# The prompts cores' opening in another order, in a two-layer diffusion trunk on eight cores

### Which function is being tuned?

```python
def adaln_in(x, g, mod):
    shift, scale, gate = jnp.split(mod[:, None, :], 3, axis=-1)
    return rms_norm(x, g) * (1 + scale) + shift, gate

def hyena_filters(length, w1, b1, freq, w2, b2, w3):
    ...
    hid = jnp.sin(fr * (z @ w1 + b1))
    hid = jnp.sin(fr * (hid @ w2 + b2))
    filt = (hid @ w3).reshape(length, HY_ORDER, 2, HY_CH)
    window = jnp.exp(-t * deltas[None, :])
    return filt * window[:, None, None, :]

def bidir_long_conv(z, k_fwd, k_bwd, skip):
    kc = jnp.concatenate([k_fwd, jnp.zeros_like(k_fwd[:1]), k_bwd[:0:-1]], axis=0)
    spec = jnp.fft.rfft(z, n=2 * length, axis=1) * jnp.fft.rfft(kc, axis=0)[None]
    y = jnp.fft.irfft(spec, n=2 * length, axis=1)[:, :length]
    return y + z * skip

lam = jnp.exp(jnp.sum(lq1 * lk1)) - jnp.exp(jnp.sum(lq2 * lk2)) + lam_init
hp, gate_p = adaln_in(xp, norm_g[layer], silu(c_ctx) @ w_mod[layer] + b_mod[layer])
```

### What was edited?

FRONT for prompts is reordered: the first three filter steps come ahead of the first tokens and the first modulation block. The skip row is split by GpSimd into three bf16 rows whose sum is the f32 row, and three bf16 one-row matmuls take the place of the f32 one. ScalarE casts the spectrum tiles in place of VectorE. The setup loads come in another order (identity, vecB, filter inputs, then vecA), the forward transform table follows token tile 0 rather than 3, and the lambda work is split: its sums, its exponential and its final operations are placed apart, the last at the end of VectorE's opening. On VectorE the copy of transposed tiles comes one step of FRONT later.

```diff
--- before.py
+++ after.py
@@ -345,8 +345,10 @@
                 fa, fb = RV(49664, [2, 512], BF16), RV(55808, [2, 512], BF16)
-                FRONT = [("S", 0), ("M", 0), ("S", 1), ("X", 0), ("S", 2), ("X", 2), ("S", 3), ("M", 1), ("X", 4), ("S", 4),
-                         ("X", 6), ("S", 5), ("M", 2), ("M", 3), ("H", 0)]
+                FRONT = [("S", 0), ("S", 1), ("S", 2), ("X", 0), ("M", 0), ("S", 3), ("X", 2), ("S", 4), ("X", 4), ("M", 1),
+                         ("S", 5), ("X", 6), ("M", 2), ("M", 3), ("H", 0)]
+                skip3 = ybuf[0:1, 0:3, :]
+                skip_r = ybuf[0:1, 4:6, :].rearrange("p a b -> p (a b)").bitcast(F32)
                 Yp = RV(24576, [4, 4 * 512], BF16).rearrange("p r (s c) -> p r s c", s=4)
@@ -651,10 +653,10 @@
                     pe.wait_ge("ld_id", "f")
+                    pe.wait_ge("ld_vb", "all")
+                    te.transpose(pb[3][:, 0:128], vrow[1][:], ident_f[:]).then_inc(*done("set_pe", "vB"))
                     pe.wait_ge("ld_va", "all")
                     te.transpose(pb[2][:, 0:128], vrow[0][:], ident_f[:]).then_inc(*done("set_pe", "vA"))
-                    pe.wait_ge("ld_vb", "all")
-                    te.transpose(pb[3][:, 0:128], vrow[1][:], ident_f[:]).then_inc(*done("set_pe", "vB"))
                     bank_free[2] = [("set_dve", "vA")]
@@ -802,7 +804,7 @@
                         pe.wait_ge("filt_dve", ("fab", o))
-                        pe.wait_ge("ld_skip", "all")
+                        pe.wait_ge("skip_pool", "lo")
                         pe.wait_ge("set_dve", "ones")
@@ -812,9 +814,11 @@
                             if r % 2 == 0:
-                                mm = te.matmul(pb[b], ones_f[0:1, :], skiprow[:, o, :], start=False, stop=True)
+                                for i in range(3):
+                                    mm = te.matmul(pb[b], ones_b[0:1, :], skip3[:, i, o * 512:(o + 1) * 512],
+                                                   start=False, stop=(i == 2))
                             mm.then_inc(*done("filt_pe", ("k", o, r)))
-                            bank_free[b] = [("filt_dve", ("k", o, r))]
+                            bank_free[b] = [("filt_act", ("k", o, r))]
@@ -1213,8 +1217,8 @@
                     filt("S")
+                    front_s()
                     lam()
-                    front_s()
                 else:
@@ -1331,6 +1335,18 @@
                     first_fill(f)
+                if role == "prompts":
+                    for blk in range(4):
+                        fill(d_evin, blk * 256)
+                    flat = skiprow.rearrange("p o c -> p (o c)")
+                    pool.wait_ge("ld_skip", "all")
+                    gp.tensor_scalar(skip3[:, 0, :], flat, 1.0, None, ALU.mult).then_inc(*done("skip_pool", "hi"))
+                    pool.wait_ge("skip_pool", "hi")
+                    gp.tensor_tensor(skip_r, flat, skip3[:, 0, :], ALU.subtract).then_inc(*done("skip_pool", "r"))
+                    pool.wait_ge("skip_pool", "r")
+                    gp.tensor_scalar(skip3[:, 1, :], skip_r, 1.0, None, ALU.mult).then_inc(*done("skip_pool", "mid"))
+                    pool.wait_ge("skip_pool", "mid")
+                    gp.tensor_tensor(skip3[:, 2, :], skip_r, skip3[:, 1, :], ALU.subtract).then_inc(*done("skip_pool", "lo"))
                 for l in range(2):
@@ -1340,7 +1356,8 @@
                                     ends(pool, ("P", 0, "att"), ("P", 0, "wout"))
-                                fill(d_evin, blk * 256)
+                                if g != "P" or blk >= 4:
+                                    fill(d_evin, blk * 256)
                                 if g == "S" and blk % 2 == 1:
@@ -1393,13 +1410,13 @@
                 def setup():
-                    sy.dma_start(out=vrow[0][:], in_=d_vecA).then_inc(*done("ld_va", "all", 16))
                     sy.dma_start(out=ident_f[:], in_=d_identf).then_inc(*done("ld_id", "f", 16))
                     sy.dma_start(out=vrow[1][:], in_=d_vecB).then_inc(*done("ld_vb", "all", 16))
+                    for t, d in ((zp[0:33, 0:LS if role == "latents" else LP], d_zpos["S" if role == "latents" else "P"]),
+                                 (w1s[:], d_w1), (w2s[:], d_w2)):
+                        sy.dma_start(out=t, in_=d).then_inc(*done("ld_hy", "all", 16))
+                    sy.dma_start(out=vrow[0][:], in_=d_vecA).then_inc(*done("ld_va", "all", 16))
                     sy.dma_start(out=lamrow[:], in_=d_lam).then_inc(*done("ld_lam", "all", 16))
-                    for t, d in ((w1s[:], d_w1), (w2s[:], d_w2),
-                                 (zp[0:33, 0:LS if role == "latents" else LP], d_zpos["S" if role == "latents" else "P"])):
-                        sy.dma_start(out=t, in_=d).then_inc(*done("ld_hy", "all", 16))
                     if role == "latents":
@@ -1419,10 +1436,10 @@
                                 *done(f"ld_x{t}", g, 16))
-                            if g == "P" and t in (3, 7):
-                                for dst, src in (((FfP, d_FfP),) if t == 3 else ((FinvP, d_FinvP),)):
+                            if g == "P" and t in (0, 7):
+                                for dst, src in (((FfP, d_FfP),) if t == 0 else ((FinvP, d_FinvP),)):
                                     sy.dma_start(out=dst, in_=src).then_inc(
-                                        *done("ld_tab" if t == 3 else "ld_inv", "all", 16))
+                                        *done("ld_tab" if t == 0 else "ld_inv", "all", 16))
                     if role == "latents":
@@ -1506,6 +1523,8 @@
                     ac.activation(sc[:, :, 1], vA[:, 80:88], AF.Silu).then_inc(*done("set_act", "sc"))
+
+                def lam_exp():
                     act.wait_ge("set_dve", "lamsum")
@@ -1556,6 +1575,12 @@
                                         *done("filt_act", ("win", kt)))
+                                lam_exp()
+                        elif what == "S" and k in (3, 5):
+                            o = k // 2 - 1
+                            for r in range(4):
+                                act.wait_ge("filt_pe", ("k", o, r))
+                                ac.copy(Kspec[:, o, r, :], pb[4 + r]).then_inc(*done("filt_act", ("k", o, r)))
                         elif what == "T":
@@ -1868,10 +1894,13 @@
                     ve.memset(epsc[:], EPS).then_inc(*done("set_dve", "ones"))
+                    dve.wait_ge("set_pe", "vB")
+                    ve.tensor_copy(vB[:], pb[3][:, 0:128]).then_inc(*done("set_dve", "vB"))
                     dve.wait_ge("set_pe", "vA")
                     ve.tensor_copy(vA[:], pb[2][:, 0:128]).then_inc(*done("set_dve", "vA"))
-                    dve.wait_ge("set_pe", "vB")
-                    ve.tensor_copy(vB[:], pb[3][:, 0:128]).then_inc(*done("set_dve", "vB"))
+                    dve.wait_ge("set_dve", "vA")
+
+                def lam_sums():
                     dve.wait_ge("ld_lam", "all")
@@ -1879,6 +1908,8 @@
                     ve.reduce_sum(lamt[:, 1:2], lamrow[:, 128:192], AX.X).then_inc(*done("set_dve", "lamsum"))
+
+                def lam():
                     dve.wait_ge("set_act", "lamexp")
@@ -1887,8 +1918,6 @@
                                      ALU.mult).then_inc(*done("set_dve", "subg"))
-
-                def lam():
                     dve.wait_ge("set_pe", "lam")
@@ -1933,12 +1962,10 @@
                         ve.tensor_copy(hid2b[0:64, 0:1], hidB[:, 0:1]).then_inc(*done("filt_dve", "half"))
-                        lam()
+                        lam_sums()
                     raw = []
                     for what, k in FRONT:
-                        for t in raw:
-                            next_raw(g, 0, t)
-                        raw = []
+                        before, raw = raw, []
                         if what == "S":
@@ -1969,10 +1996,11 @@
                                         *done("filt_dve", ("K-", o, k)))
+                        for t in before:
+                            next_raw(g, 0, t)
                     if g == "S":
                         marks.note(((g, 0, "filt"), "dve"), "filt_dve")
-                    else:
-                        lam()
+                    lam()
@@ -2006,6 +2034,8 @@
                         sine_argument("P", k, 0, ("P", k - 1, 0) if k else None)
+                        if k == 1:
+                            lam_sums()
                         return
@@ -2016,8 +2046,10 @@
                         for kt in range(2):
-                            if (o, kt) != (0, 0):
-                                dve.wait_ge("filt_dve", ("fab", o) if kt else ("k", o - 1, 3))
+                            if kt:
+                                dve.wait_ge("filt_dve", ("fab", o))
+                            elif o:
+                                dve.wait_ge("filt_pe", ("k", o - 1, 3))
                             for d, f in ((0, f1), (1, f2)):
@@ -2029,16 +2061,13 @@
                         return
```

(7 more changed lines are left out.)

### What does the profiler show before the change?

One profiled execution on the slowest core, in us unless ns is written; L12 is line 12 of the kernel. 1 busy time (PEld: TensorE's weight loads), 2 busy tenths in 40 slices (PEclk: granted clock), 3 DMA queues, 4 the chain that ended last, 5 costly groups with the idle time before them and its releaser, 6 DMA issues.

```text
span 857.3 us, 14577 instructions; the slowest of 8 cores (811.1 to 857.3 us)
## 1 busy us (share of the span) xinstructions
PE 711.5 (83%) x4848; PEld 403.9 (47%) x4848; DVE 488.0 (57%) x952; ACT 433.5 (51%) x890; POOL 138.4 (16%) x108
## 2 busy tenths in 40 slices
PE   1379997798886988997797869899897989898883
PEld 0234443356634654443566535654644554563451
DVE  2565766953336885758824337953642663561574
ACT  2703577312246856553322366767745548944542
POOL 3000110111014321201110033301104321010000
PEclk9999999899987999999999978999999999999998
DMA  8992991759816006855739660028764005484012
GB/s 188 235 130 62 198 134 25 99 65 155 156 47 97 1 2 82 100 66 72 101 45 166 135 99 2 2 36 131 142 116 50 1 2 76 74 186 159 25 75 101
DMA packets 102363, 77.98 MB, mean 91 GB/s; under 512 B 3753, under 2 KB 97611, under 8 KB 102284
## 3 DMA queue, kind: packets, MB, share of 16 engines
q0 software_dynamic: 82240, 45.88, 42.1%
q1 hardware_dynamic: 20044, 31.10, 10.7%
HBM read 101.87 MB, written 20.97 MB: 143 GB/s over the span
## 4 chain that ended last, share of the span: by engine, by line
PE 56%; DVE 15%; ACT 12%; DMA 8%; issue 7%; DVEq 0%; ACTq 0%; POOLq 0%; POOL 0%; SPq 0%
PE pball L975 15%; PE pball L853 12%; PE pball L1194 10%; PE pball L1064 4%; DMA ndk<-sb_ring 3%; DVE sb_x L2511 3%; DMA ndv<-sb_ring 3%; ACT sb_region L1724 3%; PE pball L942 2%; ACT sb_region L1727 2%; PE pball L962 2%; DVE sb_region L2147 2%; PE pball L1096 2%; DMA sb_x<-w_mod 2%; ACT sb_region L1759 1%
## 5 line engine op out<-in xcount | busy, mean ns | idle before, releaser
L1796 ACT ACTIVATE sb_region<-pball 128x1024 bf16<-128x1024 f32 x64 | 63.7, 1020 | 43.9 <-PE pball L1096 43.8
L975 PE MATMUL pball<-sb_hT,sb_wbuf 128*128 128x512 bf16 x320 | 73.3, 386 | 1.5 <-DVE sb_gate_bc L2492 1.4
L975 PE MATMUL pball<-sb_region,sb_wbuf 128*128 128x512 bf16 x320 | 71.4, 379 | 0.0
L1787 ACT COPY sb_ring<-pball 128x256 f32<-128x256 f32 x80 | 29.4, 373 | 73.3 <-DMA ndv<-sb_ring 20.8
L1194 PE MATMUL pball<-sb_wide,sb_ybuf 128*128 128x256 bf16 (+1 forms) x256 | 48.5, 334 | 11.4 <-DVE sb_x L2511 10.2
L1706 ACT CAST sb_region<-pball 128x1024 bf16<-128x1024 f32 x32 | 30.8, 1019 | 40.1 <-DVE sb_hT L2163 10.7
L975 PEld LDWEIGHTS pball<-sb_hT,sb_wbuf 128*128 128x128 bf16 x320 | 31.6, 99 | 41.0 <-issue 5.3
L975 PEld LDWEIGHTS pball<-sb_region,sb_wbuf 128*128 128x128 bf16 x320 | 31.3, 98 | 37.1 <-issue 0.3
L2051 DVE SCALAR_TENSOR_TENSOR sb_region<-sb_region,sb_vA 128x1024 f32<-128x1024 f32 x24 | 30.8, 1285 | 30.7 <-ACT sb_region L1672 30.7
L1272 POOL DMA_DIRECT2D sb_wbuf<-ev_w_in x20 | 17.6, 882 | 189.1 <-PE pball L853 110.5
L1150 PE MATMUL pball<-sb_region 128*128 128x130 bf16 x512 | 39.7, 236 | 9.3 <-DVE sb_ring L2439 9.2
(11 more groups left out here) (206 smaller groups left out, 1541.7 us busy)
## 6 DMA issues: line engine op xcount, KB each, us to landing
sb_wbuf<-ev_w_in POOLq DMA_DIRECT2D x20, 512.0 KB, 8.0
sb_x<-xp SPq DMA_DIRECT2D x16, 512.0 KB, 8.1
y_p<-sb_x SPq DMA_DIRECT2D x16, 512.0 KB, 3.5
sb_wbuf<-od_w_in POOLq DMA_DIRECT2D x14, 512.0 KB, 7.2
sb_ring<-ev_w_in POOLq DMA_DIRECT2D x12, 512.0 KB, 8.6
sb_x<-w_mod POOLq DMA_DIRECT2D x4, 1024.0 KB, 33.1
sb_modw<-w_mod POOLq DMA_DIRECT2D x8, 512.0 KB, 6.1
sb_ring<-w_mod POOLq DMA_DIRECT2D x8, 512.0 KB, 6.2
```

Of the source, the lines that this page charges most:

```text
L975: mm = te.matmul(pb[b], wb[:, kc, c2 * 128:(c2 + 1) * 128], HT(*a.tag)[:, kc, tb * 512:(tb + 1) * 512], start=(kc == 0), stop=(kc == 7))
L1796: ac.activation(E[i % 8], pball[:, b * 512:(b + 2) * 512], AF.Exp, scale=a.scale).then_inc(*done("att_act", (a.tag, "E", i)))
```

### How fast was the old version?

| | us |
|---|---|
| median of 3 runs | 859.73 (858.42 to 863.61) |
| the profiled execution | 858.68 |
| its span on the slowest core (core 7, prompts) | 857.3 |
| spans of the prompts cores | 856.6, 857.2, 852.2, 857.3 |
| spans of the latents cores | 814.2, 816.3, 811.1, 812.8 |
| TensorE busy, core 7 | 711.5 (83%) |
| VectorE, ScalarE, GpSimd busy, core 7 | 488.0, 433.5, 138.4 |

### What did the forecast say?

The prompts cores' opening, a chain alternating TensorE, VectorE and ScalarE, delays conv; earlier spectrum steps and cheaper skip rows offset late squares and the lambda wait. Conv 1 us later: 859.7 + 1 = 860.7 us; predicted 860.5, range 856.0 to 864.5.

### Faster or slower?

The edit cost 1.1% of the run time.

The changed kernel took 870.41 us (median of 4 runs, 869.98 to 870.77) against 860.13 us of the kernel before on the same chip: a ratio of 1.0114, 95% interval 1.0082 to 1.0146. It is slower by 10 us, outside the range of the prediction.

A forecast was written before the change was run, and what follows sets the result against it.

The forecast's parts named there:

- conv's start sets most of the time, and only the prompts cores count: Prompts cores' opening: conv, mostly TensorE work, waits for shifted hT (71.98 us before); nothing behind its start changes.
- the squares behind the casts: ScalarE in the opening: squares of tiles 2, 3 and 6, 7 behind spectrum casts add about 5 us to the chain twice.
- the wait for lambda: End of the opening: lambda operations follow the shift, so conv starts about 3.9 us after it begins instead of 0.7.
- the lead that was to pay for both: Early opening: second sine step near 15.2 us instead of 18.7, first spectrum step near 32 instead of 40.7, 9 us ahead.
- the saving of the bf16 rows: Spectrum steps: skip row 1.3 us as three bf16 matmuls instead of 2.00, 1.5 us less per step, 3 us in all.
- the forecast for the start of the shift: End of the prompts opening: the shift into hT starts at 69.9 us instead of 71.3.
- two starts of conv: End of the opening: conv starts near 73.8 us, or near 71 at TensorE's higher clock; middle 1 us later than before.
- The higher rate: TensorE in the opening: if it runs the denser matmuls at its higher clock, conv starts near 71 us instead of 73.8.

### Why was the prediction wrong?

It forecast no change (860.5 us, at most 864.5) and the kernel became 10 us slower (870.41 against 860.13). What slowed the kernel is mainly what the prediction named: the squares of ScalarE standing behind its spectrum casts put conv's start 9.4 us back. The step that failed is another: it let the first spectrum step start near 32 us, without a term for GpSimd's new work on the skip row. That work stretched VectorE's operations in the two sine steps, the step started at 36.80, and the lead that was to pay for the squares was 3.7 us instead of 9. Smaller misses follow below.

**Right: conv's start sets most of the time, and only the prompts cores count.** Conv's first matmul, the first projection behind the opening, moved from 71.6 to 72.0 us to 79.5 to 80.3 us, 8.2 us in the mean, and 8.2 of the 10.3 us are that. The prediction let nothing change behind conv's start. In the profiles that stretch took 784.0 us before (mean of the four prompts cores) and 785.7 to 788.5 us in the changed kernel and the four variants of it. The cores of one profile differ among themselves by 3.8 to 9.2 us in this stretch, and no run isolates the difference; its cause stays open.

**Right, and the main cause of the slowdown: the squares behind the casts.** The prediction said that with ScalarE casting the spectrum tiles ahead of the squares of tiles 2, 3 and 6, 7, about 5 us enter the chain twice. With nothing but all eight squares put back ahead of the casts, the second taps started at 44.96 us instead of 49.76 and conv at 70.80 us instead of 80.21 (slowest cores), so it was about 4.7 us each time. The kernel took 862.50 us, ratio to the kernel before 1.0013 (0.9989 to 1.0036), 8 us less than the changed kernel, with the casts still on ScalarE. TensorE's wait between the first spectrum step and the next turns went from 3.42 us, and 1.02 us before the second turn, to none. ScalarE is off the chain as long as it runs ahead (before, its squares were done by 39 us, and the first spectrum step ended at 48.3); the casts, which wait for TensorE, made it take its turns in step with TensorE. That the casts would do no harm back on VectorE is likely from this, but not shown.

**Right: the wait for lambda.** The prediction gave 3.9 us from the start of the shift to conv's first matmul, where it had been 0.7. It was 3.87. With the lambda operations put back ahead of the shift, conv started at 76.6 to 77.2 us and the kernel took 867.74 us.

**Wrong: the lead that was to pay for both.** The prediction set the second sine matmul near 15.2 us and the first spectrum step near 32; they came at 19.19 and 36.80. Without GpSimd's operations on the skip row, and with the f32 skip matmul, they came at 15.62 and 32.20, and the kernel took 868.26 us. So 4.6 of the 4.8 us that were missing belong to GpSimd's work, and the rest of this step of the prediction held.

- GpSimd's split of the skip row has no term in the prediction, which prices only the matmuls. Its four operations (2.77, 2.11, 2.76 and 2.11 us) ran from 12.04 to 22.25 us, over both sine steps, and VectorE's operations between SBUF tiles took 0.91, 2.16, 1.20 and 1.30 us instead of 0.28, 0.28, 0.42 and 0.28: 4.3 us on the chain of core 5. On the other three prompts cores the stretch from the first filter matmul to the first taps grew by 3.6 to 4.3 us. The Trainium skill, page "SBUF — State Buffer", section "Who interferes with whom", says that GpSimd and VectorE share a pair of SBUF ports, that VectorE's copies and tensor-scalar operations in their two-port modes contend for it, and that the later one is blocked until the other ends; an operation of VectorE with two SBUF inputs contends too, with a GpSimd operation that reads SBUF. On core 5 three of the four agree: they end at 14.96, 17.22 and 22.39 us, within 0.15 us of the ends of GpSimd's operations (14.81, 17.07, 22.25), and the operation that reads PSUM kept its 0.53 us. The fourth, with two SBUF inputs, ended at 18.53, in the midst of a GpSimd operation that ran to 19.99; so it was slowed but not held to the end, if the GpSimd span is exact. Nor was every operation held: on core 7 a tensor_scalar at 14.10 us took its 0.28 us inside a GpSimd operation of 12.43 to 15.26. That GpSimd's work stretches these operations is shown; that it is by this rule throughout is not.
- The wait for vecA (a load of small vectors) cost little against the forecast. TensorE's transpose of vecA stands ahead of the first filter matmul, which began at 12.18 us (before: 11.04). What was lost there came back from ScalarE, which no longer loads a table between VectorE's last operation and the first sine (1.28 us before). Together they leave at most the 0.4 us between 15.62 and 15.2. But the wait is on the chain: in the kernel with squares and lambda ahead and the f32 skip row, vecA's transpose came some 2 us late on one core, and conv started there at 68.0 us instead of 65.8 to 66.6. Issued at 5.0 to 5.2 us each time, the load let the transpose start anywhere from 11.4 to 13.8 us. No run moves the transpose out of the way.

**Mis-sized: the saving of the bf16 rows.** The prediction took 1.3 us for three bf16 matmuls in place of 2.0 us. They took 1.46 us in place of 2.07. From its first matmul to the first one of its last tile, a spectrum step took 5.54 us instead of 6.81, so the two steps saved 2.5 us, not 3. The net of the three rows was a loss of 2 us: 4.6 us of lead against these 2.5.

Together: the forecast for the start of the shift was 69.9 us and it was 76.3. Of the 6.4 us, 4.8 were lost ahead of the first spectrum step and 1.6 between it and the shift: 0.5 is the smaller saving, and VectorE's copies of the transposed tiles, which were moved one step later and have no term in the prediction, put 1.2 us on the chain ahead of the second spectrum step. The squares took 9.4 us and not the 10 of the forecast, so about 0.5 us is left without a cause. From the start of the shift the forecast gave two starts of conv, 73.8 us and, with TensorE's matmuls at their higher rate, 71; the middle of these is 0.4 us behind before, not 1, so the sum is a little high in itself. The higher rate did not come before conv: the 128x512 bf16 matmuls of both spectrum steps took the times of the kernel before. It did come early on one core of the kernel with the squares put back, whose conv started at 66.6 us, 4.2 us ahead of the slowest core's.

With all three causes put back (squares ahead, lambda ahead, f32 skip row), conv started at 65.8 to 68.0 us, 5.3 us ahead of the kernel before in the mean, so the order of the filter steps and of the loads is itself worth having; but the kernel took 858.86 us, ratio 0.9967 (0.9942 to 0.9992), about 3 us less by that ratio, not 5. The profile has the missing part behind conv's start (786.9 us against 784.0); what it is stays open.

### What carries over to other kernels?

When the steps of an opening are reordered, look at each in-order engine and ask what it used to do ahead of time: work that was off the chain because the engine ran ahead joins the chain as soon as one operation in front of it waits for another engine. Give an idle GpSimd work only after looking at what VectorE does in those microseconds: if VectorE's operations between SBUF tiles are then on the chain, some of GpSimd's time becomes theirs (here 3.6 to 4.3 us of 9.75). A small one-off result (lambda here) belongs ahead of the last long step of its engine, not behind it, where the consumer's next matmul stands in line for it.

### What did the runs show of the hardware that was not expected?

TensorE's granted clock fell in the middle of the opening in two of the kernels. With the squares ahead of the casts, core 7 ran matmuls without a break from 34.2 to 46 us, and then (timeline in stretches: from and to, length, TensorE busy and its instructions, granted clock, DMA share, GB/s):

```profile
45.00:48.00 3.00, 1.04 (x5) 1.00 1.10 152
48.00:51.00 3.00, 0.00 (x0) 0.58 1.16 124
51.00:54.00 3.00, 0.95 (x10) 0.50 1.10 116
```

It stayed at 0.50, the level of 1.2 GHz, until about 76 us, beyond conv's start at 70.8. All four prompts cores showed such a fall in that kernel (one of them only behind 60 us) and three of the four in the one with all three causes put back; in the kernels before and after it was 1.00 up to 90 us on all of them. The two kernels are those in which TensorE goes from the first spectrum step to the turns and taps without a wait, but the kernel before has an unbroken run of matmuls from 59 to 70 us and no fall, so what brings it about is not shown. No cost of it can be seen. Inside the opening a matmul at 0.50 took what it took at 1.00 in the kernel after (37.74, below):

```profile
56.56 1.46 PE L818 MATMUL pball<-sb_ybuf,sb_ones_b 1*128 1x512 bf16 x3
```

And the first forty matmuls of conv took 10.44 to 11.40 us on the four cores, within the 10.19 to 11.72 of the kernels before and after.

And a granted clock of 1.00 in the opening did not mean that a matmul ran at the rate of conv's later ones. The same three one-row matmuls, first in the changed kernel (core 5, granted clock 1.00), then in the kernel with the squares ahead (core 5, also 1.00):

```profile
37.74 1.46 PE L818 MATMUL pball<-sb_ybuf,sb_ones_b 1*128 1x512 bf16 x3
```

```profile
36.88 0.82 PE L818 MATMUL pball<-sb_ybuf,sb_ones_b 1*128 1x512 bf16 x3
```

On that one core the matmuls from 36.88 us to the second taps ran almost twice as fast, behind an unbroken run that had begun at 33.4, which is why conv started there at 66.6 us and not at 70.8. So in this opening the recorded clock of 1.00 is no proof of the rate; the time of a known matmul is.
